# One more empty piece between the square of a head norm and the matmul that sums it

**Profiler page.** One profiled execution on the slowest core, in us unless ns is written; L12 is line 12 of the kernel. 1 busy time (PEld: TensorE's weight loads), 2 busy tenths in 40 slices (PEclk: granted clock), 3 DMA queues, 4 the chain that ended last, 5 costly groups with the idle time before them and its releaser, 6 DMA issues.

```text
span 1892.0 us, 30763 instructions; the slowest of 8 cores (1872.1 to 1892.0 us)
## 1 busy us (share of the span) xinstructions
PE 1645.7 (87%) x11223; PEld 1064.5 (56%) x11342; DVE 820.6 (43%) x1244; ACT 744.8 (39%) x1246; POOL 143.7 (8%) x283
## 2 busy tenths in 40 slices
PE   1878888988989898789999999898498899898995
PEld 1543445656656656444444446787375667666662
DVE  3754445444444344311212122243436466765775
ACT  4755556665666666751111110033322322223321
POOL 0010202002002100001111100000000010010100
PEclk9877789999999999999999999999799999999997
DMA  9679996996996999158897862921159699698896
GB/s 251 184 96 115 109 122 90 116 111 81 114 115 80 114 120 126 60 112 124 131 134 115 131 100 96 232 92 44 25 119 241 160 214 238 171 217 201 203 238 215
DMA packets 57084, 263.09 MB, mean 139 GB/s; under 512 B 10464, under 2 KB 10720, under 8 KB 49312
## 3 DMA queue, kind: packets, MB, share of 16 engines
q0 software_dynamic: 27168, 152.06, 58.7%
q1 hardware_dynamic: 29760, 108.96, 17.6%
HBM read 404.65 MB, written 73.40 MB: 253 GB/s over the span
## 4 chain that ended last, share of the span: by engine, by line
PE 72%; DVE 9%; ACT 7%; issue 6%; DMA 4%; SPq 1%; DVEq 0%; ACTq 0%
PE psum L1117 12%; PE psum L586 11%; PE psum L1530 11%; PE psum L1122 6%; PE psum L1566 5%; PE psum L607 5%; PE psum L1305 5%; PE psum L933 4%; PE psum L915 3%; PE psum L1552 3%; DMA arena<-wbf 2%; PE psum L1465 2%; DVE arena L1474 2%; ACT arena L546 2%; DMA arena<-wobf 1%
## 5 line engine op out<-in xcount | busy, mean ns | idle before, releaser
L586 PE MATMUL psum<-arena 128*128 128x512 bf16 (+1 forms) x1029 | 280.6, 405 | 5.6 <-issue 3.3
L1530 PE MATMUL psum<-arena 128*128 128x256 bf16 x2048 | 244.8, 273 | 2.7 <-DMA arena<-wbf 2.7
L1530 PEld LDWEIGHTS psum<-arena 128*128 128x128 bf16 x2048 | 200.5, 98 | 53.2 <-issue 4.9
L1117 PE MATMUL psum<-arena 128*128 128x512 bf16 x1001 | 224.7, 379 | 1.2
L926 ACT ACTIVATE arena<-psum 128x512 bf16<-128x512 f32 x352 | 196.1, 593 | 31.4 <-PE psum L915 30.8
L933 PE MATMUL psum<-arena 128*128 128x256 bf16 x832 | 162.3, 277 | 33.8 <-ACT arena L923 25.9
L586 PEld LDWEIGHTS psum<-arena 128*128 128x128 bf16 x1072 | 107.3, 103 | 109.2 <-issue 53.5
L1117 PEld LDWEIGHTS psum<-arena 128*128 128x128 bf16 x1024 | 100.2, 98 | 120.6
L915 PE MATMUL psum<-arena 78*128 78x256 bf16 x832 | 163.1, 277 | 0.0
L559 DVE SCALAR_TENSOR_TENSOR arena<-psum,arena 64x512 bf16<-64x512 f32 (+3 forms) x121 | 89.4, 739 | 161.8 <-ACT arena L556 104.2
L1555 DVE TENSOR_TENSOR arena<-psum,arena 128x1024 f32<-128x1024 f32 x128 | 153.9, 1222 | 7.4 <-PE psum L1552 0.9
(11 more groups left out here) (152 smaller groups left out, 1807.4 us busy)
## 6 DMA issues: line engine op xcount, KB each, us to landing
wbf<-wexp POOLq DMA_DIRECT2D x108, 512.0 KB, 43.1
arena<-wbf SPq DMA_DIRECT2D x108, 512.0 KB, 12.4
arena<-wexp POOLq DMA_DIRECT2D x84, 512.0 KB, 10.7
arena<-win POOLq DMA_DIRECT2D x58, 512.0 KB, 10.1
arena<-xs SPq DMA_DIRECT2D x24, 1024.0 KB, 8.7
arena<-wobf SPq DMA_DIRECT2D x14, 1024.0 KB, 6.5
wobf<-wo POOLq DMA_DIRECT2D x8, 1024.0 KB, 63.1
arena<-wup POOLq DMA_DIRECT2D x16, 512.0 KB, 12.9
```

The lines of the kernel that those rows point to most:

```text
L586: prog.add("pe", lambda e, k=k: e.matmul(PS(bank, 0, n), lhsT=wslot[s][:, k, :], rhs=src[:, k, lo:lo + n], start=(k == 0), stop=(k == 15)) ...
L1117: prog.add("pe", lambda e, k=k, bank=bank, wt=wt, tl=tl: e.matmul(PS(bank), lhsT=wt[:, k, :], rhs=hTo[:, k, tl:tl + 512], start=(k == 0), ...
L1530: prog.add("pe", lambda e, k=k, f=f, bank=bank, Wv=Wv: e.matmul(PS(bank, f * 256, f * 256 + 256), lhsT=Wv[:, k, :], rhs=X[:, k, e4 * 256:( ...
```

**Timings so far.**

| what | value |
| --- | --- |
| time, median of 3 runs | 1895.05 us (1894.25 to 1897.78) |
| profiled execution, its own time | 1893.52 us |
| span of the profiled core (the slowest, core 6) | 1892.0 us |
| spans of the 8 cores | 1872.1 to 1892.0 us |
| PE / DVE / ACT busy, whole span | 1645.7 / 820.6 / 744.8 us |
| PE / ACT busy from 400 to 500 us | 90.64 / 64.68 us |
| granted clock from 110 to 200 / from 400 to 500 us | 0.72 / 1.00 |

**Task.**

```python
def rms_norm(x, g):
    xf = x.astype(jnp.float32)
    y = xf * lax.rsqrt(jnp.mean(xf * xf, axis=-1, keepdims=True) + EPS)
    return (y * g.astype(jnp.float32)).astype(x.dtype)

def reference(...):
    h = rms_norm(x, g_mix)
    proj = h @ w_in
    qa, ka, va, qb, kb, vb, gate_a, gate_b = jnp.split(proj, cuts, axis=-1)
    qa = rms_norm(qa.reshape(B, S, SWA_Q_HEADS, HEAD_DIM), q_norm_swa)
    ka = rms_norm(ka.reshape(B, S, SWA_KV_HEADS, HEAD_DIM), k_norm_swa)
    qb = rms_norm(qb.reshape(B, S, MOBA_HEADS, HEAD_DIM), q_norm_moba)
    kb = rms_norm(kb.reshape(B, S, MOBA_HEADS, HEAD_DIM), k_norm_moba)
    y_a = swa_attention(qa, ka, va, sinks).reshape(B, S, SWA_Q_DIM) @ w_up_swa
    y_b = moba_attention(qb, kb, vb).reshape(B, S, MOBA_DIM) @ w_up_moba
    merged = jax.nn.sigmoid(gate_a) * y_a + jax.nn.sigmoid(gate_b) * y_b
    x = x + merged @ w_out
    h = rms_norm(x, g_ffn)
    return x + hierarchical_moe(h, ...)
```

**Modification.** A second empty piece is put into the queue between the square and `b`, so every head norm has four pieces in the queue where it had three. Nothing is computed by it.

```diff
@@ -562,6 +562,7 @@
             if after is not None:
                 after()
         a()
+        defer(lambda: None)
         defer(lambda: None)
         defer(b)
         return defer(c)
```

**After the run.** Change in run time: -0.41%.

Ten runs of each kernel, taken together: 1897.49 us median before, 1887.14 us with the extra piece; the ratio of the undisturbed runs is 0.9959, with a 95% interval of 0.9948 to 0.9969. (A few executions in which a whole die ran slower are left out of every ratio, but not of the medians.) That is 0.41%, 7.8 us, faster. The forecast was 14 us.

A forecast was written before the change was run, and what follows sets the result against it. TensorE was taken to bound the stretch, busy 90.64 us from 400 to 500 us. Of 20.1 us of waits, 12.4 + 1.5, about 14 us, were to be gained, giving 1881 us, from 1873 to 1892 us.

The forecast's parts named there:

- The mechanism: Norms' summing matmul on TensorE: falls behind the next step's four matmuls, about 1 us, so the square is always done.
- The step that failed: Block-sparse waits for the square: 80% of 12.4 and 3.1 us kept as gain, 12.4 us; some slack moves to value matmuls.
- the norm's result come half a unit later: Head norms: the result comes half a unit later, but its readers lie in a later segment; no loss counted.
- The rival named in the forecast: ScalarE: waiting logarithm holds back exponentials, value matmuls wait 0.7 us at 36 places, 25 us lost, about 1905 us; slower 0.08.
- What a stall costs: TensorE ahead of the summing matmul: idle for 0.40 us until the square, 0.60 us long, is done.
- The sliding-window part: Sliding-window waits of 4.6 us: a third gained, 1.5 us, since VectorE's products hold the value matmuls anyway.

**Why the forecast was right on the direction and wrong on the size.**

**The mechanism.** The forecast said that with a second empty piece the summing matmul falls behind the next projection step's four matmuls and no longer waits for the square. That was right: from 330 to 780 us this wait went from 12.4 us on the slowest core to 0.4, and VectorE and ScalarE got no more work (820.4 and 745.8 us busy, against 820.6 and 744.8).

**The step that failed** was the share that would be kept. Of 15.5 us of such waits in the block-sparse stretch, 80% or 12.4 us were counted as gain, with some slack to move into the value matmuls' waits for ScalarE's exponentials, 19.0 us before. Measured, the stretch went from 517.8 to 514.5 us, 3.3 us (medians of 8 cores): on core 3, 14.8 us of waits for the square went, and the value matmuls' waits for exponentials grew from 32.3 to 45.9 us. On another chip the stretch took 514.4 us with the piece for the block-sparse norms alone, against 518.6 with it for the others alone. The forecast had let the norm's result come half a unit later, since its readers lie in a later segment. What it left out is work that does not read the result but stands behind it on VectorE. The 19.0 us showed it: they are waits for the exponentials of the diagonal score tiles, and ahead of these ScalarE itself stood idle for VectorE's mask addition, 87.5 us in 55 waits on core 3.

**The main cause.** The waits came back at the exponentials, and most of them (9.3 of 13.6 us on core 3) at the diagonal score tiles, on VectorE. It scales the normalised keys (1.53 us a norm), then sums them by blocks (1.27 us), and in the same order it adds the mask of the diagonal tiles, whose exponentials TensorE's value matmuls wait for. The extra piece delays that tail by half a unit, and TensorE, without its stall, needs the masked tile sooner. At one such tile the mask addition began when the sums ended, in either kernel. Before, that was 2.7 us after its scores, and the value matmul did not wait; with the extra piece it was 3.4 us, and the value matmul stood idle for 0.90 us. At the 14 tiles of core 3 whose addition follows the sums at once, such waits grew from 2.7 to 10.3 us. With the sums left out of both kernels, the same change shortened the stretch from 515.9 to 504.1 us, 11.8 us instead of 3.3. About 3 of these 8.5 us cannot be put down to the sums: what a lower granted clock cost TensorE grew by 1.7 us in the pair with the sums and fell by 2.6 in the pair without. By TensorE's waits alone the change earned 8.8 us without the sums and 3.2 with them.

That VectorE takes its instructions strictly in order is also what the Trainium skill says ("ACT/DVE are strict FIFO", TensorE: Matmul & The Clock Gate, in the section on the 16 sub-arrays of the array); the trace agrees, with 0.01 us between the end of the sums and the start of the addition.

**Late tail or early TensorE.** Both count. With the later matmul but the logarithm, exponential and scaling in their old place (the logarithm reading squares in place of their sum) the stretch took 511.2 us, 3.2 us less than with the later tail. With the old matmul and the later tail it took 521.0 us, 2.4 us more than with the old order. So moving the matmul is worth about 7 us and moving the tail costs about 3. The waits for the exponentials of the other tiles grew from 6.5 to 10.8 us; they stayed at 10.9 with the tail put back and were 5.8 with the matmul put back. That part is TensorE arriving sooner.

**The rival named in the forecast**, that the logarithm would wait on ScalarE until the step's matmuls are through and hold back the exponentials, was the right kind of loss, in the main on the wrong engine. On core 3 ScalarE stood idle for the summing matmul for 3.0 us, 3 times, in the whole stretch.

**What a stall costs** was under-read too. The 0.40 us of idle per stall left out 0.16 us, since a matmul is recorded as 0.38 us long though the next one starts 0.22 us after it where nothing waits: from step to step, 2.08 us before and 1.52 after, a stall was 0.56 us. By that, 38 stalls on core 3 were worth about 21 us and not 15, and the share given back was larger still. If 0.16 us are added to every gap, which is an estimate from this one kind of stall, the three kinds of wait account for the stretch: 47.5 us in 78 gaps before and 46.3 us in 63 gaps after make 3.6 us, and core 3's stretch went from 517.8 to 514.1. Without the sums the gaps make 11.8, 7.6 and 9.6 us on cores 3, 4 and 5, where the stretch fell by 12.9, 11.5 and 11.9 us. Most of what is missing on cores 4 and 5 is the granted clock: (1 - granted clock), added up over the stretch, went from 10.2 to 6.8 and from 8.5 to 6.8 us there. About 1 us or less on each core stays unexplained.

**The sliding-window part** was forecast at 1.5 us. Between the two traces the stretches ahead of the block-sparse one (the projections ahead of attention, then the sliding-window units) fell by 2.7 and 1.9 us, and by 1.0 and 1.8 us with the piece for these norms alone against the piece for the others alone. Some of it is the clock: before, cores 6 and 7 were granted 0.80 and 0.79 from 113 to 305 us, the other cores 0.83 to 0.87, and without these two cores the stretches fell by about 1.7 and 0.7 us. For the projections ahead of attention nothing had been forecast, because no wait for a square was seen there. The cause there was only read from the traces: before, on core 3, a logarithm held ScalarE idle for 1.56 us, since its summing matmul stood behind value projections that had themselves waited 1.58 us for VectorE; later in that stretch a projection waited 5.12 us for VectorE where it waits 1.66 us now. How much of this part is real stays open: 0.9991 (0.9978 to 1.0004) for this half alone does not settle it. That 7.8 us were gained although the block-sparse stretch gave 3.3 is thus in part luck: the rest lies in stretches for which the forecast had 1.5 us.

**What to carry to other kernels.**

When a wait on the bounding engine is taken away by moving one instruction, list what moves along with it on the other engines, and look at what stands next in their order: here a norm's scaling and sums came to stand ahead of a mask addition that the bounding engine waits for. If the consumer of a stage is already waited for now and then (19.0 us here), its waits are not spare room but the next limit, and a share kept of 80% needs evidence from a place where the two meet. The gain that was lost can be found by leaving out the suspected neighbour from both kernels and comparing the differences.

**What was not expected of the hardware.**

A short stall of TensorE costs more than its recorded idle time: 0.56 us from step to step for 0.40 us of idle, since the record of the matmul ahead of it runs on for 0.16 us past the point at which the next could have started. And leaving out VectorE work that is not the bottleneck (about 35 us of 209 busy in the stretch) gave 1.9 us in the old order (517.8 to 515.9, on two chips) but about 10 in the new (514.4 or 514.5 to 504.1, some 3 us of it by a higher granted clock): whether an engine with 40% load matters depended on when its instructions came.
